# Two of eight past K pages: VectorE multiplies, ScalarE sums the heads

## The chip, the cores and the metric

The kernel runs on one core of one Trainium2 chip. The metric is the device time of one execution in microseconds. Engines are named by their roles: TensorE (PE in the profile, PEld for its weight loads), VectorE (DVE), ScalarE (ACT), GpSimd (POOL) and SyncE (SP), whose queue issues most DMAs here.

## The reference

One decoder layer is computed for a prompt of 256 tokens and for eight sample tokens that share all weights. The part that matters here is branch A for the samples: each of the eight sample queries is scored against 1024 past keys, which lie in eight pages of 128 keys in a paged pool.

```python
k_past = cache_k[l][page_table].reshape(DB, past_len, A_HEADS, A_DH)   # 8 queries, 8 pages of 128 keys, 8 heads x 128
...
s_sel = jnp.einsum('bqhd,bhqsjd->bhqsj', qf, ks) * scale
```

A score is thus a product of a key with the query, summed over the 128 columns of one head, for every key, head and query. The softmax over these scores and the sum over the V pages follow later. In the same layer the per-channel gates sigmoid(h @ w_gate) scale the projections of the three branches, and the large matrix products of that part run at the same time as the scores.

## The kernel before

Each engine has its own program, written out by hand, and semaphores tie them together. All large products are made in three matmuls of split operands. A weight unit lies in `raw` as loaded; ScalarE copies it rounded into `splitH` (`act_split`, line 520), VectorE subtracts to get the rest into `splitL` (`dve_split`, line 526), and TensorE multiplies (lines 569 to 571). VectorE's split of a unit waits for ScalarE's split of the same unit (`hi_ready`), TensorE's unit waits for VectorE's (`split_ready`), and ScalarE's split waits until TensorE has used what stood in that place of `splitH` (`unit_used`).

The scores of the past K pages are made in the stage of the first gate branch (`split_gates` with r = 0). It goes through i = 0 to 3 and c = 0 and 1, so eight half-steps, one for each sample query. In a half-step four weight units are split: units 2 and 3 of this half-step (128x1024 elements each) and units 0 and 1 of the next one (128x2048 each). In VectorE's program two pages stand behind each of these four splits (`dve_page`, line 1600): one instruction for each page and head multiplies the page's 128 columns with the query and adds them up, and a second short one writes the sum into `Sb`. After the last page of a query VectorE copies its 64 scores into the tile A_S (line 1605). Ahead of units 3 and 1 it also takes part in emptying the products from PSUM: `gate_evac_dve` scales one pair (line 1568) or multiplies by the gate (line 1574). ScalarE's program in a half-step has the four splits and, behind the second, two sigmoids (`gate_evac_act`, line 1559).

On VectorE the first half-step pair (i = 0) is written out, and the other three are a loop; on ScalarE all four are a loop. K pages are loaded by SyncE's queue into four slots of `kvA` (page g goes to slot g % 4), as soon as `kv_used` of that slot says that the page before is used.

Of the kernel before, what the change touches and what calls it, by code (L numbers as in the profile page):

```python
# [23 lines left out]
ALU = mybir.AluOpType  # L24
ACT = mybir.ActivationFunctionType
AX = mybir.AxisListType

P = 128
D_MODEL, SEQ, DEC, PAST, PAGE = 2048, 256, 8, 1024, 128
A_HEADS, A_DH, MOBA_BLOCK, MOBA_TOPK, T5_BUCKETS, T5_MAX_DIST = 8, 128, 256, 3, 32, 128  # L30
# [8 lines left out]
NPAGES = PAST // PAGE  # L39
# [56 lines left out]
def build(nc, d, o, sem, PS, block):  # L96
# [6 lines left out]
    def at(name, shape, offset, dt=F32):  # L103
        return nc.alloc_sbuf_tensor_at(name, [P, *shape], dt, offset=base + offset)
# [100 lines left out]
    kvA = at("kvA", [V_RING, BR_W], A_MID)  # L205
    qBA = at("qBA", [2, BR_W], A_MID + 16384)
    orow = at("orow", [2, 2, P], A_EV + 4 * ROWT)
    DEC_A = A_MID + 24576
    Sb = at("Sb", [2, NPAGES, A_HEADS], A_EV + 4 * ROWT)
# [19 lines left out]
    def dec_tiles(kind, where, pages, heads):  # L229

        w = DEC * pages * heads * 4
        t = {n: at(f"{kind}_{n}", [DEC, pages, heads], where + k * w) for k, n in enumerate(("S", "L"))}
        g = where + 2 * w
        for k, n in enumerate(("mp", "mx", "se", "rd", "om", "eo", "t", "x1")):
            t[n] = at(f"{kind}_{n}", [DEC, heads], g + k * DEC * heads * 4)
        g += 8 * DEC * heads * 4
        t["oS"] = at(f"{kind}_oS", [BT, DEC], g)
        t["o2"] = at(f"{kind}_o2", [BT, DEC], g + 256)
        if kind == "A":
            t["gate"] = at("A_gate", [DEC, N_BLOCKS, heads], g + 512)  # L240
            t["excl"] = at("A_excl", [DEC, N_BLOCKS, heads], g + 1536)
            t["cmp"] = at("A_cmp", [DEC, heads], g + 2560)
        return t

    DA = dec_tiles("A", DEC_A, NPAGES, A_HEADS)
# [49 lines left out]
    kv_used = [sem(f"kv_used{s}") for s in range(V_RING)]  # L295
    page_full = [sem(f"page_full{s}") for s in range(V_RING)]
    q_in = [sem(f"q_in{s}") for s in range(2)]
    qb_in = [sem(f"qb_in{s}") for s in range(2)]
    kq_ready = sem("kq_ready")
    gate_ps, sum_ps, d_sb, d_exp, d_max, d_maxall, d_logit = map(sem, (  # L300
        "gate_ps", "sum_ps", "d_sb", "d_exp", "d_max", "d_maxall", "d_logit"))
    own_ready, r_all_done, samp_sq, samp_ms, samp_var, samp_sqrt, m_done, a_done = map(sem, (
# [4 lines left out]
    s_in_place, x_kept, x_back = sem("s_in_place"), sem("x_kept"), sem("x_back")  # L307
# [59 lines left out]
    def wait_count(eng, s, n):  # L367

        if not (isinstance(n, int) and n <= 0):
            eng.wait_ge(s, n)  # L370

    def first_apart(eng, n, body):

        body(0)
        with eng.Fori(1, n) as i:
            body(i)
# [300 lines left out]
    def v_slot(k, g):  # L677
        v = NPAGES * k + g
        keys_full, keys_used = (DEC * NPAGES // 4, DKA.base // 4 + DEC * NPAGES // 4) if v % V_RING < 4 else (0, 0)
        return v % V_RING, 16 * (keys_full + v // V_RING + 1), keys_used + v // V_RING + 1  # L680
# [662 lines left out]
    DKA = Decode("A", NPAGES, A_HEADS, kvA, qBA, DA, "qa", 2 * DEC * 2, A_DH ** -0.5, oaH, oaL)  # L1343
# [246 lines left out]
    def dve_page(dve, i, c, g):  # L1590

        s = g % 4
        n0 = DKA.base // 4
        if g == 0:
            dve.wait_ge(q_in[c], i * 16 + 16)
            wait_count(dve, s_in_place, i * 2 + (c - 1))
        dve.wait_ge(page_full[s], i * 64 + 16 * (2 * c + g // 4 + 1))
        for h in range(A_HEADS):
            k = kvA[:, s, h * P:(h + 1) * P]
            last = nc.vector.tensor_tensor_reduce(k, k, qBA[:, c, h * P:(h + 1) * P], 1.0, 0.0,  # L1600
                                                  ALU.mult, ALU.add, Sb[:, c, g, h:h + 1])
        last.then_inc(kv_used[s], 1)
        if g == NPAGES - 1:
            dve.wait_ge(kv_used[s], i * 4 + (n0 + 2 * c + 2))
            nc.vector.tensor_copy(DA["S"][:, bass.ds(i * 2 + c, 1), :, :], Sb[:, c:c + 1, :, :]
                                  ).then_inc(s_in_place, 1)

    def split_gates(split, eng, r):
        on_act = split is act_split

        def body(i):
            B = i + (B_GATE + 4 * r)
            evac = (gate_evac_act if on_act else gate_evac_dve)(eng, i, r)
            for c in range(2):
                nB, n_c = (B, 1) if c == 0 else (B + 1, 0)
                for j, (b, cc, u, nk) in enumerate(((B, c, 2, 4), (B, c, 3, 4), (nB, n_c, 0, UK), (nB, n_c, 1, UK))):
                    if not on_act and j % 2:
                        evac(B, c, j // 2)
                    split(eng, b, cc, u, nk, True)
                    if on_act and j % 2:  # L1620
                        evac(B, c, j // 2)
                    if not on_act and r == 0:
                        dve_page(eng, i, c, 2 * j)
                        dve_page(eng, i, c, 2 * j + 1)
                    if r == 1 and on_act and j == 3:
                        s, _, used = v_slot(2 * i + c, NPAGES - 1)
                        act_row_copy(eng, PAST_ROWS + 2 * i + c, kv_used[s], used)
                    if r == 1 and not on_act and j == 2 and 2 * i + c:
                        dve_row_out(eng, PAST_ROWS + 2 * i + c - 1, DA["oS"], 1)

        if r == 1:
            for i in range(4):
                body(i)
            if not on_act:
                dve_row_out(eng, PAST_ROWS + DEC - 1, DA["oS"], 1)
        elif on_act or r == 2:
            with eng.Fori(0, 4) as i:
                body(i)
        else:
            first_apart(eng, 4, body)  # L1640

    STATE_ROWS, MEM_ROWS, PAST_ROWS = 0, DEC, 2 * DEC

# [17 lines left out]
    def act_row_copy(act, n, made, count):  # L1661
        act.wait_ge(made, count)
        if n >= 2:
            act.wait_ge(row_turned, n - 1)
        nc.scalar.activation(orow[:, n % 2, :, :], PS[:, row_bank(n), 0:2 * P].rearrange("p (a c) -> p a c", a=2),
                             ACT.Copy).then_inc(row_sb, 1)
# [9 lines left out]
    def dve_row_out(dve, n, out, pitch):  # L1676

        dve.wait_ge(row_turned, n + 1)
        for et in range(2):
            c0 = et * (P + pitch)  # L1680
            last = nc.vector.tensor_copy(out[:, et:BT:2, n % DEC:n % DEC + 1],
                                         PS[:, turn_bank(n), c0:c0 + 3 * (32 + 2 * pitch) + 1:32 + 2 * pitch].unsqueeze(2))
        last.then_inc(row_out, 1)
# [296 lines left out]
    def _(act):  # L1980
# [50 lines left out]
        act_turns(act, "a")  # L2031
        act_attend(act, KA)
        split_gates(act_split, act, 0)
        act_softmax(act, DKA)
        split_gates(act_split, act, 1)
        split_gates(act_split, act, 2)
        for i in range(2):
            split_body(act_split, act, B_OUT + i, act_next_h(act, 2, G_FFN2, i))
# [146 lines left out]
```

## Time and profile before

| | us |
|---|---|
| median of three runs | 3036.84 (3036.56 to 3045.53) |
| profiled execution, its own time | 3033.87 |
| span of its profile | 3031.7 |
| stage with the K pages, first split on VectorE to last score copy | 1600.13 to 1787.48, so 187.35 |

Times in rows are microseconds from the start of the span unless they stand behind "mean", which is ns. A row of the timeline has start, duration, engine, line, operation and tiles, and in brackets the idle time of that engine before it with what ended it. The duration of an instruction on VectorE or ScalarE overlaps the next one's a little, so the distance from start to start is what one costs in a row of them.

### The profile page before, as it was taken

The numbers are of one execution on the slowest core, as the hardware profiler recorded it, in microseconds if no ns is written. First come the engines' busy times: TensorE is split into PE (matmuls) and PEld (weight loads), VectorE is DVE, ScalarE is ACT, GpSimd is POOL, SyncE is SP. The second block draws the span as 40 slices with busy tenths as digits, with TensorE's granted clock in tenths as the row PEclk, the third lists the DMA queues.
The fourth block names the chain that finished last, engine by engine and source line by source line (L and its number), as shares of the span: only waits on it lengthen the run. The fifth ranks groups of instructions, "written<-read, shape, count | busy, mean of one in ns | idle before, by whom it ended". The sixth has DMA issues, their size and how long they took to land.

```text
span 3031.7 us, 52669 instructions
## 1 busy us (share of the span) xinstructions
PE 2752.4 (91%) x22299; PEld 2663.5 (88%) x22299; DVE 1568.2 (52%) x2538; ACT 1057.8 (35%) x912; POOL 27.4 (1%) x52
## 2 busy tenths in 40 slices
PE   7999999999999973878638859999999999999998
PEld 7999999999999961776628758899999999999998
DVE  4445554555566445362328874455454555455454
ACT  5433333333353332222233323333343333333344
POOL 0000000000000000000010000000000000000000
PEclk9999999999999985998879979999999999999999
DMA  7565555555566537566439969955655555555553
GB/s 225 177 229 181 183 185 181 181 184 181 159 202 197 181 102 265 179 234 221 111 69 356 329 229 320 336 180 176 206 174 181 180 181 181 180 181 183 182 160 101
DMA packets 500315, 594.36 MB, mean 196 GB/s; under 512 B 12184, under 2 KB 471192, under 8 KB 499376
## 3 DMA queue, kind: packets, MB, share of 16 engines
q1 hardware_dynamic: 485136, 559.13, 56.1%
q0 software_dynamic: 4912, 19.35, 2.3%
q10 hardware_dynamic: 10112, 13.70, 1.3%
q8 instruction: 111, 1.82, 0.3%
q14 instruction: 44, 0.36, 0.0%
HBM read 569.82 MB, written 22.32 MB: 195 GB/s over the span
## 4 chain that ended last, share of the span: by engine, by line
PE 39%; DVE 7%; DMA 2%; ACT 1%; issue 1%; POOL 0%; DVEq 0%; SPq 0%; ACTq 0%; POOLq 0%
PE PS L569 12%; PE PS L570 12%; PE PS L571 12%; DVE kvA L1600 3%; DVE splitL L526 2%; DMA scratch_t<-t5row 1%; PE PS L687 1%; DMA kvA<-cache_k 1%; ACT splitH L520 0%; DVE PS L1568 0%; DMA xT<-scratch_x 0%; PE PS L626 0%; DMA bias<-scratch_t 0%; PE PS L826 0%; ACT sqb L1303 0%
## 5 line engine op out<-in xcount | busy, mean ns | idle before, releaser
L526 DVE TENSOR_TENSOR splitL<-raw,splitH 128x2048 fp32r<-128x2048 f32 x464 | 1011.6, 2180 | 867.5 <-ACT splitH L520 848.4
L520 ACT ACTIVATE splitH<-raw 128x2048 fp32r<-128x2048 f32 x464 | 846.2, 1829 | 1547.5 <-PE PS L571 1522.4
L569 PE MATMUL PS<-hH,splitH 128*128 128x264 f32 x4608 | 1318.2, 286 | 26.9 <-DVE splitL L526 19.6
L570 PE MATMUL PS<-hL,splitH 128*128 128x264 f32 x4608 | 1310.6, 284 | 0.0
L571 PE MATMUL PS<-hH,splitL 128*128 128x264 f32 x4608 | 1309.6, 284 | 0.0
L569 PEld LDWEIGHTS PS<-hH,splitH 128*128 128x128 f32 x4608 | 873.0, 189 | 39.2 <-DVE splitL L526 24.2
L570 PEld LDWEIGHTS PS<-hL,splitH 128*128 128x128 f32 x4608 | 873.6, 190 | 0.1
L571 PEld LDWEIGHTS PS<-hH,splitL 128*128 128x128 f32 x4608 | 869.0, 189 | 0.0
L569 PE MATMUL PS<-hidH,splitH 128*128 128x264 f32 x1408 | 401.6, 285 | 0.6 <-DVE splitL L526 0.5
L570 PE MATMUL PS<-hidL,splitH 128*128 128x264 f32 x1408 | 399.0, 283 | 0.0
L571 PE MATMUL PS<-hidH,splitL 128*128 128x264 f32 x1408 | 398.6, 283 | 0.0
L569 PEld LDWEIGHTS PS<-hidH,splitH 128*128 128x128 f32 x1408 | 265.2, 188 | 1.8 <-issue 0.9
L570 PEld LDWEIGHTS PS<-hidL,splitH 128*128 128x128 f32 x1408 | 265.2, 188 | 0.2
L571 PEld LDWEIGHTS PS<-hidH,splitL 128*128 128x128 f32 x1408 | 264.0, 188 | 0.0
L1600 DVE CUSTOM_DVE_ANT_0 kvA<-kvA,qBA 128x128 f32<-128x128 f32 x512 | 111.2, 284 | 0.3 <-DMA kvA<-cache_k 0.2
L569 PE MATMUL PS<-memH,splitH 128*128 128x256 f32 x256 | 74.3, 290 | 7.7 <-DVE splitL L526 7.7
L569 PE MATMUL PS<-mgH,splitH 128*128 128x264 f32 x256 | 74.7, 292 | 2.7 <-DVE splitL L526 2.7
L571 PE MATMUL PS<-memH,splitL 128*128 128x256 f32 x256 | 73.3, 287 | 0.0
L570 PE MATMUL PS<-memL,splitH 128*128 128x256 f32 x256 | 73.3, 286 | 0.0
L570 PE MATMUL PS<-mgL,splitH 128*128 128x264 f32 x256 | 73.2, 286 | 0.0
L571 PE MATMUL PS<-mgH,splitL 128*128 128x264 f32 x256 | 73.1, 286 | 0.0
L718 DVE TENSOR_TENSOR EV<-EV,PS 128x528 f32<-128x528 f32 x44 | 31.0, 704 | 73.3 <-PE PS L571 73.3
(319 smaller groups left out, 1964.9 us busy)
## 6 DMA issues: line engine op xcount, KB each, us to landing
raw<-ffn_w SPq DMA_DIRECT2D x240, 1024.0 KB, 5.2
raw<-w_in SPq DMA_DIRECT2D x64, 1024.0 KB, 5.4
raw<-w_gate SPq DMA_DIRECT2D x48, 1024.0 KB, 7.1
kvA<-cache_k SPq DMA_DIRECT2D x64, 512.0 KB, 6.8
kvA<-cache_v SPq DMA_DIRECT2D x64, 512.0 KB, 5.5
raw<-ffn_w SPq DMA_DIRECT2D x32, 768.0 KB, 4.6
raw<-w_mem_kv SPq DMA_DIRECT2D x16, 1024.0 KB, 5.5
raw<-w_out SPq DMA_DIRECT2D x16, 1024.0 KB, 5.4
```

Of the source, the lines that this page charges most:

```text
L520: nc.scalar.activation(splitH[:, s, tiles, :], raw[:, u, 0:nk, :], ACT.Copy).then_inc(hi_ready, 1)
L526: nc.vector.tensor_tensor(splitL[:, s, tiles, :], raw[:, u, 0:nk, :], splitH[:, s, tiles, :].bitcast(F32), ALU.subtract).then_inc(split_re ...
L569: nc.tensor.matmul(out, w_hi, H[:, k, 0:n], start=first, stop=False)
L570: nc.tensor.matmul(out, w_hi, L[:, k, 0:n], start=False, stop=False)
L571: last = nc.tensor.matmul(out, w_lo, H[:, k, 0:n], start=False, stop=final)
L687: last = nc.tensor.matmul(PS[32 * j:32 * j + A_HEADS, row_bank(PAST_ROWS + k), 0:2 * P], DA["L"][:, k, g, :], kvA[:, s, 2 * j * P:2 * (j + ...
L718: nc.vector.tensor_tensor(prod, EV[:, 2 * c:2 * c + 2, :], pair(1), ALU.mult).then_inc(pair_free[1], 1)
L1600: last = nc.vector.tensor_tensor_reduce(k, k, qBA[:, c, h * P:(h + 1) * P], 1.0, 0.0, ALU.mult, ALU.add, Sb[:, c, g, h:h + 1])
```

## The change

For pages 3 and 7 of each query VectorE runs one multiplication over all 1024 columns, written back into the page's slot, and raises a new semaphore `key_prod`. ScalarE waits for it and runs one copy for each head with an accumulated output, which sums 128 columns; the last one frees the slot. The scores of a query are copied to A_S later: behind page 0 of the next query, and for the last query behind the loop.

```diff
         dve.wait_ge(page_full[s], i * 64 + 16 * (2 * c + g // 4 + 1))
+        if g % 4 == 3:
+            nc.vector.tensor_tensor(kvA[:, s, :], kvA[:, s, :], qBA[:, c, :], ALU.mult).then_inc(key_prod, 1)
+        else:
+            for h in range(A_HEADS):
+                k = kvA[:, s, h * P:(h + 1) * P]
+                last = nc.vector.tensor_tensor_reduce(k, k, qBA[:, c, h * P:(h + 1) * P], 1.0, 0.0,
+                                                      ALU.mult, ALU.add, Sb[:, c, g, h:h + 1])
+            last.then_inc(kv_used[s], 1)
+        if g == 0 and not (isinstance(i, int) and c == 0):
+            dve_scores_in_place(dve, i, c - 1)
+
+    def dve_scores_in_place(dve, i, k):
+
+        n0 = DKA.base // 4
+        for s in (2, 3):
+            dve.wait_ge(kv_used[s], i * 4 + (n0 + 2 * k + 2))
+        nc.vector.tensor_copy(DA["S"][:, bass.ds(i * 2 + k, 1), :, :], Sb[:, k % 2:k % 2 + 1, :, :]
+                              ).then_inc(s_in_place, 1)
+
+    def act_page_sums(act, i, c, g):
+
+        s = g % 4
+        act.wait_ge(key_prod, i * 4 + (2 * c + g // 4 + 1))
         for h in range(A_HEADS):
             k = kvA[:, s, h * P:(h + 1) * P]
-            last = nc.vector.tensor_tensor_reduce(k, k, qBA[:, c, h * P:(h + 1) * P], 1.0, 0.0,
-                                                  ALU.mult, ALU.add, Sb[:, c, g, h:h + 1])
+            last = nc.scalar.activation(k, k, ACT.Copy, accum_out=Sb[:, c, g, h:h + 1])
         last.then_inc(kv_used[s], 1)
-        if g == NPAGES - 1:
-            dve.wait_ge(kv_used[s], i * 4 + (n0 + 2 * c + 2))
-            nc.vector.tensor_copy(DA["S"][:, bass.ds(i * 2 + c, 1), :, :], Sb[:, c:c + 1, :, :]
-                                  ).then_inc(s_in_place, 1)
...
                     if on_act and j % 2:
                         evac(B, c, j // 2)
+                    if on_act and r == 0:
+                        if j % 2:
+                            act_page_sums(eng, i, c, 2 * j + 1)
                     if not on_act and r == 0:
                         dve_page(eng, i, c, 2 * j)
                         dve_page(eng, i, c, 2 * j + 1)
...
             first_apart(eng, 4, body)
+            dve_scores_in_place(eng, 3, 1)
```

On ScalarE this is the end of the first half-step in the body of the loop, from the second sigmoid to the first splits of the half-step behind it; a row with x8 is eight instructions, and "128x2048" are units 0 and 1, "128x1024" units 2 and 3.

```order
 L1559 ACTIVATE EV<-PS,gT 128x264
-L516 REGISTER_ALU
-L519 REGISTER_ALU
-L520 ACTIVATE splitH<-raw 128x2048
-L519 REGISTER_ALU
-L520 ACTIVATE splitH<-raw 128x2048
+L1620 REGISTER_ALU
+L1623 ACTIVATE kvA,Sb<-kvA 128x128 x8
+L516 REGISTER_ALU
+L519 REGISTER_ALU
+L520 ACTIVATE splitH<-raw 128x2048
+L519 REGISTER_ALU
+L520 ACTIVATE splitH<-raw 128x2048
```

Eight sums, which wait for VectorE's product of page 3, now stand ahead of the split of unit 0; eight more stand in the same way behind the split of unit 1.

On VectorE this is the end of page 3 in the first half-step, before the change:

```order
L526 TENSOR_TENSOR splitL<-raw,splitH 128x1024
L1600 ISA kvA,Sb<-kvA,qBA 128x128
L1600 ISA Sb 128x1
...
L526 TENSOR_TENSOR splitL<-raw,splitH 128x2048
L1600 ISA kvA,Sb<-kvA,qBA 128x128
L1600 ISA Sb 128x1
```

And here is the same place of the changed kernel:

```order
L526 TENSOR_TENSOR splitL<-raw,splitH 128x1024
L1603 ISA kvA,Sb<-kvA,qBA 128x128
L1603 ISA Sb 128x1
...
L1599 TENSOR_TENSOR kvA<-kvA,qBA 128x1024
L526 TENSOR_TENSOR splitL<-raw,splitH 128x2048
L1603 ISA kvA,Sb<-kvA,qBA 128x128
L1603 ISA Sb 128x1
```

Sixteen instructions of page 3 have become one, and the split of unit 0 stands directly behind it, with pages 4 and 5 behind that split as before.

## Rows read from the trace of the kernel before

**Rows 1.** The page's chain that ended last, shares of the span by line.

```profile
PE PS L569 12%; PE PS L570 12%; PE PS L571 12%; DVE kvA L1600 3%; DVE splitL L526 2%; DMA scratch_t<-t5row 1%; PE PS L687 1%; DMA kvA<-cache_k 1%; ACT splitH L520 0%; DVE PS L1568 0%; DMA xT<-scratch_x 0%; PE PS L626 0%; DMA bias<-scratch_t 0%; PE PS L826 0%; ACT sqb L1303 0%
```

**Rows 2.** Windows of the stage: busy us of PE, PEld, DVE, ACT, POOL; PEclk, DMA, GB/s.

```profile
1595.00:1788.00 193.00, 151.85 (x1137) 147.78 (x1136) 174.38 (x1080) 62.91 (x56) 0.00 (x0) 0.92 0.90 323
1610.00:1688.00 78.00, 66.18 (x515) 64.13 (x514) 77.31 (x474) 27.52 (x24) 0.00 (x0) 0.98 1.01 357
```

**Rows 3.** Groups by form on VectorE, 1595 to 1788: the splits of 128x1024.

```profile
L526 DVE TENSOR_TENSOR splitL<-raw,splitH 128x1024 fp32r<-128x1024 f32 x16 | 19.5, 1219 | 21.3 <-issue 11.6 <-ACT splitH L520 9.7
```

**Rows 4.** VectorE's timeline, the first query.

```profile
1600.13 1.22 DVE L526 TENSOR_TENSOR splitL<-raw,splitH 128x1024 fp32r<-128x1024 f32 x1 [9.71 <-ACT splitH L520]
...
1604.77 0.71 DVE L1568 TENSOR_TENSOR PS<-PS,rinv 128x528 f32<-128x528 f32 x1
1605.39 1.22 DVE L526 TENSOR_TENSOR splitL<-raw,splitH 128x1024 fp32r<-128x1024 f32 x1
1606.53 0.28 DVE L1600 CUSTOM_DVE_ANT_0 kvA<-kvA,qBA 128x128 f32<-128x128 f32 x1
...
1609.92 2.29 DVE L526 TENSOR_TENSOR splitL<-raw,splitH 128x2048 fp32r<-128x2048 f32 x1
1612.13 0.28 DVE L1600 CUSTOM_DVE_ANT_0 kvA<-kvA,qBA 128x128 f32<-128x128 f32 x1
...
1621.97 1.22 DVE L526 TENSOR_TENSOR splitL<-raw,splitH 128x1024 fp32r<-128x1024 f32 x1
```

**Rows 5.** VectorE's timeline, the end of the stage.

```profile
1787.28 0.20 DVE L1605 COPY A_S<-Sb 128x64 f32 x1 [0.16 <-DVE Sb L1600]
```

**Rows 6.** ScalarE's timeline, second query and the loop's turn.

```profile
1628.12 1.91 ACT L520 ACTIVATE splitH<-raw 128x2048 fp32r<-128x2048 f32 x1
...
1633.62 1.28 ACT L520 ACT_TABLE_LOAD   x1
1640.10 1.06 ACT L520 ACTIVATE splitH<-raw 128x1024 fp32r<-128x1024 f32 x1 [5.20 <-PE PS L571]
```

**Rows 7.** ScalarE's timeline, exponentials with an accumulated sum, prompt attention.

```profile
1565.99 0.40 ACT L1303 ACTIVATE sqb<-sqb,MX 128x128 f32<-128x128 f32 x1
1566.30 0.19 ACT L1303 ACTIVATION_READ_ACCUMULATOR sqb<-sqb,MX 128x1 f32 x1
1566.39 0.49 ACT L1303 ACTIVATE sqb<-sqb,MX 128x256 f32<-128x256 f32 x1
```

**Rows 8.** Groups by form on ScalarE, whole span: 128x256 with and without a bias tile.

```profile
L1303 ACT ACTIVATE sqb<-sqb,MX 128x256 f32<-128x256 f32 x16 | 8.0, 497 | 4.0 <-DVE MX L1270 3.6
...
L1069 ACT ACTIVATE rt<-rs 128x256 f32<-128x256 f32 x4 | 1.7, 416 | 2.2 <-DVE rs L1089 2.2
```

**Rows 9.** Timeline of ScalarE in the third gate branch.

```profile
2000.97 0.85 ACT L1559 ACTIVATE EV<-PS,gT 128x264 f32<-128x264 f32 x2 [4.66 <-DVE PS L1568]
2001.72 1.91 ACT L520 ACTIVATE splitH<-raw 128x2048 fp32r<-128x2048 f32 x1
...
2012.11 2.01 ACT L520 ACTIVATE splitH<-raw 128x1024 fp32r<-128x1024 f32 x2 [4.23 <-PE PS L571]
```

**Rows 10.** Timeline of VectorE in the same stretch.

```profile
2000.10 0.72 DVE L1568 TENSOR_TENSOR PS<-PS,rinv 128x528 f32<-128x528 f32 x1 [3.48 <-PE PS L571]
...
2003.66 2.29 DVE L526 TENSOR_TENSOR splitL<-raw,splitH 128x2048 fp32r<-128x2048 f32 x1 [1.72 <-ACT splitH L520]
...
2013.21 1.23 DVE L526 TENSOR_TENSOR splitL<-raw,splitH 128x1024 fp32r<-128x1024 f32 x1 [1.88 <-ACT splitH L520]
```

**Rows 11.** TensorE's timeline behind VectorE's stall at 1688.

```profile
1695.24 0.59 PE L569 MATMUL PS<-orH,splitH 128*128 128x264 f32 x1 [4.78 <-DVE splitL L526]
...
1700.68 0.42 PE L569 MATMUL PS<-orH,splitH 128*128 128x264 f32 x1
1700.90 0.42 PE L570 MATMUL PS<-orL,splitH 128*128 128x264 f32 x1
```

**Rows 12.** Windows, the same columns as rows 2, inside that stretch.

```profile
1696.00:1700.00 4.00, 4.00 (x20) 4.00 (x19) 4.00 (x28) 0.60 (x1) 0.00 (x0) 0.50 0.60 185
```

**Rows 13.** The page's DMA issues: size and median us from issue to landing.

```profile
kvA<-cache_k SPq DMA_DIRECT2D x64, 512.0 KB, 6.8
```

More of the change, by code:

```diff
@@ L298, in build @@
     qb_in = [sem(f"qb_in{s}") for s in range(2)]
-    kq_ready = sem("kq_ready")
+    kq_ready, key_prod = sem("kq_ready"), sem("key_prod")
     gate_ps, sum_ps, d_sb, d_exp, d_max, d_maxall, d_logit = map(sem, (
```

## The prediction

> **What bounds the kernel now.** Read the chain of the page first: over most of the span it is TensorE's three matmul lines, but VectorE's page instructions, line 1600, hold 3% of it, some 91 us, and the K pages' DMA 1% [rows 1]. So there is one stage that TensorE does not bound. The windows show it: from 1595 to 1788 VectorE is busy for 174.4 of 193 us, ScalarE for 62.9, and TensorE has room (151.9, counted from overlapping matmuls). In the steadiest part, 1610 to 1688, VectorE is busy for 77.3 of 78 us, and the DMA engines are full as well, with a share of 1.01 at 357 GB/s [rows 2]. VectorE's timeline gives the rhythm: the first query's work runs from 1600.13 to 1621.97, 21.84 us without a gap [rows 4]. Eight such periods are 174.7 us. The stage lasts 187.35 us, from 1600.13 to the end of the last copy at 1787.48 [rows 4, 5]. Of the 12.6 us between, 11.6 are two waits for instructions ("issue") ahead of a split [rows 3], and 1.0 is small drains and page waits. The 9.7 us in the same row lie ahead of the first split, so outside the stage.
>
> The reader is also to see what ScalarE does ahead of time. It splits unit 0 at 1628.12, while VectorE is still at the pages in front of its own split of that unit, and at the loop's turn its table load at 1633.62 lies in idle time, since the next split waits 5.20 us more for TensorE [rows 6]. ScalarE's lead is what lets VectorE run without a gap.
>
> **Part 1, what VectorE saves.** Two pages take from 1606.53 to 1609.92, so 1.70 us each [rows 4]. The new product is one f32 multiplication of 128x1024 out of SBUF into SBUF; the nearest row is the split of that shape, 1605.39 to 1606.53, 1.14 us [rows 4], or 1.22 by its busy mean [rows 3]. I take 1.14. Saved are 16 x 0.56 = 9.0 us, and 7.7 by the other row. The copy of the scores only moves, 0.2 us in either place.
>
> **Part 2, what ScalarE adds.** 16 blocks of eight sums. No Copy with an accumulated output of this size is in the trace. The nearest row is the exponential of 128x128 with an accumulated sum: 0.40 us from its start to the next start, with the read of the accumulator at 0.31 [rows 7]. It has a bias tile, which the new copy lacks; at 128x256 the instruction with a bias tile takes 497 ns and one without 416 [rows 8], so I take 0.08 off: 0.32 us for a sum, 2.56 for a block. The bounds: 0.40 (bias makes no difference), and 0.31 - 0.08 = 0.23 (reading the accumulator is hidden). Over 128 sums these are +10.2 and -11.5 us if the sums are on the path.
>
> The Trainium skill, in "VectorE: DVE Perf Modes", section on the TRN2 errata (SBUF-source operations pay a fixed extra latency per instruction), says that each small ScalarE operation pays its fixed cost again: 224 cycles plus the columns at 1.2 GHz. For 128 columns that is an estimate of 0.29 us, 2.35 for a block, with nothing said of the accumulator's read; by it the sum below would be 3.4 us smaller. This rule speaks against cutting a page into eight instructions on ScalarE, and the 0.40 us row agrees in kind.
>
> **Part 3, the new wait, on both engines.** The order of both engines shows that the sums of page 3 stand ahead of ScalarE's split of unit 0, and wait for VectorE's product. On VectorE the split of unit 0 stands directly behind that product, and waits for ScalarE's split. So nothing of the sums is hidden: VectorE has nothing to do between the product and the split, and pages 4 and 5, the gate product and the split of unit 1 are queued behind it. The same holds at page 7 with the split of unit 2 of the next half-step. ScalarE's lead is gone at two of four splits.
>
> The length of one such stall, from rows of the third gate branch, where the same handovers occur. VectorE to ScalarE: the scaling starts at 2000.10 and ScalarE's sigmoid at 2000.97; less the scaling's own 0.62 (1604.77 to 1605.39), 0.25 us [rows 4, 9, 10]. ScalarE's split to VectorE's, start to start: 1.94 us for 128x2048 (2001.72 to 2003.66) and 1.10 for 128x1024 (2012.11 to 2013.21) [rows 9, 10].
> - Behind page 3: 0.25 + 2.56 + 1.94 = 4.75 us, eight times: 38.0.
> - Behind page 7: 0.25 + 2.56 + 1.10 = 3.91 us, seven times: 27.4.
> - At three turns of ScalarE's loop the table load, 1.28 us [rows 6], now follows the sums at once and is no longer covered: 3.8.
> - Behind the last page 7 the score copy waits for the sums: 0.25 + 2.56 + 0.1 for the last accumulator read, 2.9.
>
> Together 72.1 us.
>
> **Part 4, what disappears under it.** The two issue waits of 5.8 us stand at turns of VectorE's loop, ahead of the split of unit 2 [rows 3], which is where VectorE would now wait 3.91 + 1.28 = 5.2 us anyway. The two run at the same time, so only 2 x 0.6 = 1.2 us of the 11.6 stay; should the shorter loop body need no such wait, 0.
>
> **Part 5, what stays covered.** The slot of page 3 is freed by ScalarE 1.1 us ahead of a half-step's start, and the product wants the page 1.14 + 3.5 + 0.62 + 1.14 + 1.70 = 8.1 us after the start: 9.2 us for a load that takes 6.8 when the DMA engines are full [rows 13], which they no longer are, since the period grows. SyncE's queue stands in order behind that slot, but what follows it (units 2 and 3, pages 4 and 5) waits for work of the half-step itself. Without this cover a late page would cost its lateness per query.
>
> TensorE: its unit 0 of the next half-step is ready 8.1 + 1.14 + 4.75 + 2.21 = 16.2 us after the start, its unit 1 at 22.4. The period is 21.84 - 1.12 + 4.75 + 3.91 = 29.4 us, and VectorE wants unit 1's products 4.7 us into the next, at 34.1. After the 4.78 us pause at 1695 the matmuls ran at a granted clock of 0.50, the 1.2 GHz level, 0.22 us apiece until 1700.9 [rows 11, 12]. The new pause ahead of unit 0 is as long or longer. With 5.7 us at 0.22 (26 matmuls) and the other 70 of units 0 and 1 at half of that, TensorE ends at 16.2 + 5.7 + 7.7 = 29.6, which is 4.5 us early. Covered, unless the clock stays low.
>
> **The sum.** After: 174.7 - 9.0 + 72.1 + 1.2 = 239.0 us, against 187.35: +51.7. The profiled execution took 3033.87 us, so its like after would take 3085.5; the median of the runs is 3.0 above it, 3036.84, and gives 3088.5. I predict 3088.
>
> **Rivals.**
> 1. TensorE becomes the bound of the stage. All 96 matmuls of units 0 and 1 at 0.22 take 21.1 us: done at 37.3 instead of the wanted 34.1, so 3.2 us more for each of seven handovers, +22: 3111. For it: any pause of some 5 us brought the low level [rows 11, 12], and each period now has one. Against: it had recovered by 1701, with the pause behind it.
> 2. The sums cost more: if the accumulator's read of 0.19 does not overlap the next copy, 0.32 + 0.19 + the 0.08 I took off = 0.59 us [rows 7], +34.6: 3123. Against it is the very next start at 1566.39 in that row.
> 3. The other side: ScalarE's block lies in VectorE's shadow, and only the saving counts: -9.0, and -11.6 more if the shorter loop loses its issue waits: 3016 to 3028. It decides once ScalarE can hand over its split within 0.56 us of a product. For it speaks only that ScalarE is idle for two thirds of the stage [rows 2]; against it, the order of both engines, in which the very next VectorE instruction needs ScalarE's next but eight.
> 4. No change. Even sums that cost nothing leave stalls of 8 x 2.19 + 7 x 1.35 + 3.8 + 0.4 = 31.2 us, with 6.4 of the issue waits sticking out: 174.7 - 9.0 + 31.2 + 6.4 = 203.3, +16. So this has nearly no room.
>
> **Chances and range.** The forecast (+40 to +62, by the bounds of part 2) 0.82; rival 1 0.10; rival 2 0.04; rival 3 0.02; rival 4 0.02. The forecast's own ends are 3088 - 11.5 = 3077 and 3088 + 10 = 3098; the range takes in rival 1 above, and below 3 us for the handovers: 3074 to 3112. A measurement of this kernel can tell about 0.3%, 9 us, from no change. Slower by more than that: 0.96; within: 0.02; faster: 0.02.
>
> **What the profile after would show.** VectorE idle ahead of line 526, ended by ScalarE's split, 16 times less one, 4 to 5 us each, 65 to 75 in total; ScalarE's sums starting right behind a product, 0.32 us apart; a period of 29 to 30 us; the DMA share in the stage well below 1; TensorE's granted clock lower than 0.92 in it. Wrong would be: sums that start while VectorE is still at a later instruction, idle time of VectorE ended by TensorE or by a page's DMA, or issue waits that come on top of the stalls.

## The result, and the profile after

The changed kernel takes 3082.8 us (median of 4 runs, 3081.75 to 3084.13) against 3036.7 (4 runs, 3035.82 to 3045.53): ratio 1.0147, 95% interval 1.013 to 1.0163, so 46 us slower. The forecast was 3088.

The page's chain by line, to be read beside [rows 1], has two lines of ScalarE where there was nearly nothing of it, 1% each of 3082 us.

```profile
PE PS L569 12%; PE PS L570 12%; PE PS L571 12%; DVE kvA L1603 2%; DVE splitL L526 2%; DMA scratch_t<-t5row 1%; ACT kvA L1623 1%; ACT splitH L520 1%; PE PS L687 1%; DVE kvA L1599 1%; DMA kvA<-cache_k 0%; DVE PS L1568 0%; DMA xT<-scratch_x 0%; PE PS L357 0%; PE PS L626 0%
```

The windows of the stage have the columns of [rows 2]. From 1610 to 1688 VectorE is busy for 56.4 us instead of 77.3, and the DMA engines are no longer full: 0.79 at 278 GB/s.

```profile
1595.00:1835.00 240.00, 168.07 (x1156) 163.85 (x1154) 165.08 (x840) 98.62 (x297) 0.00 (x0) 0.83 0.75 263
1610.00:1688.00 78.00, 56.93 (x379) 55.68 (x378) 56.43 (x285) 33.35 (x99) 0.00 (x0) 0.82 0.79 278
```

VectorE's timeline, to be read beside [rows 4], shows the first query: two gaps, both ended by ScalarE's split, each directly behind a product (line 1599).

```profile
1606.51 1.23 DVE L526 TENSOR_TENSOR splitL<-raw,splitH 128x1024 fp32r<-128x1024 f32 x1 [9.51 <-ACT splitH L520]
...
1615.47 1.22 DVE L1599 TENSOR_TENSOR kvA<-kvA,qBA 128x1024 f32<-128x1024 f32 x1
1621.00 2.29 DVE L526 TENSOR_TENSOR splitL<-raw,splitH 128x2048 fp32r<-128x2048 f32 x1 [4.31 <-ACT splitH L520]
...
1631.13 1.22 DVE L1599 TENSOR_TENSOR kvA<-kvA,qBA 128x1024 f32<-128x1024 f32 x1
1635.82 1.23 DVE L526 TENSOR_TENSOR splitL<-raw,splitH 128x1024 fp32r<-128x1024 f32 x1 [3.47 <-ACT splitH L520]
...
1838.29 0.20 DVE L1614 COPY A_S<-Sb 128x64 f32<-128x64 f32 x1 [2.58 <-ACT kvA L1623]
```

ScalarE's timeline has the other side. The block of page 3 begins 1.26 us after the product's start and hands over to the split eight sums later, 1616.73 to 1619.08; at the loop's turn the table load, covered in [rows 6], follows the sums at once.

```profile
1616.73 0.31 ACT L1623 ACTIVATE kvA<-kvA 128x128 f32<-128x128 f32 x1 [2.09 <-DVE kvA L1599]
1617.04 0.29 ACT L1623 ACTIVATE kvA<-kvA 128x128 f32<-128x128 f32 x1
...
1619.08 3.69 ACT L520 ACTIVATE splitH<-raw 128x2048 fp32r<-128x2048 f32 x2
...
1662.89 0.29 ACT L1623 ACTIVATE kvA<-kvA 128x128 f32<-128x128 f32 x1
1663.30 1.28 ACT L520 ACT_TABLE_LOAD   x1
1664.59 2.00 ACT L520 ACTIVATE splitH<-raw 128x1024 fp32r<-128x1024 f32 x2
```

The groups by form, 1595 to 1840, give the waits in total. The row of the smaller splits answers to [rows 3]: its idle time before was issue and the wait ahead of the stage's first split, and is now all ScalarE's.

```profile
L1623 ACT ACTIVATE kvA<-kvA 128x128 f32<-128x128 f32 x128 | 37.7, 295 | 96.1 <-DVE kvA L1599 96.1
...
L1623 ACT ACTIVATION_READ_ACCUMULATOR kvA<-kvA 128x1 f32 x128 | 23.9, 187 | 0.0
```

```profile
L1603 DVE CUSTOM_DVE_ANT_0 kvA<-kvA,qBA 128x128 f32<-128x128 f32 x384 | 84.5, 287 | 0.8 <-DMA kvA<-cache_k 0.8
L526 DVE TENSOR_TENSOR splitL<-raw,splitH 128x2048 fp32r<-128x2048 f32 x16 | 36.6, 2289 | 34.5 <-ACT splitH L520 34.5
...
L526 DVE TENSOR_TENSOR splitL<-raw,splitH 128x1024 fp32r<-128x1024 f32 x16 | 19.5, 1222 | 38.1 <-ACT splitH L520 38.1
L1599 DVE TENSOR_TENSOR kvA<-kvA,qBA 128x1024 f32<-128x1024 f32 x16 | 19.5, 1220 | 0.0
```

The stage, from the first split to the end of the last copy, is now 1606.51 to 1838.49, so 232.0 us against 187.4: +44.6. Without the 9.5 us ahead of its first split, VectorE waits 63.1 us for splits and 2.6 for the last sums. The profiled span is 50.6 us longer; the 6.0 beyond the stage's 44.6 come from ahead of it, since it starts 6.4 us later (1606.51 against 1600.13) behind work that the change doesn't touch. The reordered kernel below, with the same work, starts the stage at 1600.07, and one in which VectorE does just the work of before starts it at 1605.90, so these 6 us are not laid to the change.

### The profile page after: what moved, and what is told of

The parts are those of the page before. It is cut to its first block, busy times and chain, and to the rows that moved or that the text cites. A ratio compares the mean times of both kernels' runs of the same rounds, so it can differ in the third digit from the quotient of the medians.

```text
span 3082.3 us, 52709 instructions
## 1 busy us (share of the span) xinstructions
PE 2769.6 (90%) x22299; PEld 2678.1 (87%) x22299; DVE 1559.7 (51%) x2298; ACT 1095.5 (36%) x1168; POOL 27.4 (1%) x52
## 4 chain that ended last, share of the span: by engine, by line
PE 38%; DVE 6%; ACT 3%; DMA 2%; issue 1%; SPq 0%; POOL 0%; DVEq 0%; ACTq 0%; POOLq 0%
PE PS L569 12%; PE PS L570 12%; PE PS L571 12%; DVE kvA L1603 2%; DVE splitL L526 2%; DMA scratch_t<-t5row 1%; ACT kvA L1623 1%; ACT splitH L520 1%; PE PS L687 1%; DVE kvA L1599 1%; DMA kvA<-cache_k 0%; DVE PS L1568 0%; DMA xT<-scratch_x 0%; PE PS L357 0%; PE PS L626 0%
## 5 line engine op out<-in xcount | busy, mean ns | idle before, releaser
L1603 DVE CUSTOM_DVE_ANT_0 kvA<-kvA,qBA 128x128 f32<-128x128 f32 x384 | 84.5, 287 | 0.8 <-DMA kvA<-cache_k 0.8
L1623 ACT ACTIVATE kvA<-kvA 128x128 f32<-128x128 f32 x128 | 37.7, 295 | 96.1 <-DVE kvA L1599 96.1
```

The source lines that it names most:

```text
L1623: last = nc.scalar.activation(k, k, ACT.Copy, accum_out=Sb[:, c, g, h:h + 1])
```

## The experiments

A stage below is always from VectorE's first split to the end of the last score copy. The idle time ahead of that first split, 9.5 to 9.9 us in every kernel, is outside it.

**Sums behind the next split.** ScalarE's program does the split that VectorE needs next, and then the sums. For this its loop has the first pass written out, and the last block stands behind it.

```diff
                     if on_act and r == 0:
-                        if j % 2:
-                            act_page_sums(eng, i, c, 2 * j + 1)
+                        if j == 2:
+                            act_page_sums(eng, i, c, 3)
+                        if j == 0 and not (isinstance(i, int) and c == 0):
+                            act_page_sums(eng, i, c - 1, 7)
```

> The same work, but ScalarE runs the sums of page 3 behind its split of unit 0, and those of page 7 behind the split of unit 2 of the next half-step. Theory (the loss is only the order: VectorE's next split waits behind the sums): no stall of VectorE ended by ScalarE's split is left in the stage but the first; VectorE keeps its saving of 9.0 us, and the issue waits (11.6 us before, none in the changed kernel) stay away, so 10 to 20 us faster than before, ratio 0.993 to 0.997. Rival (the sums themselves cost, by contention with VectorE's reads or by freeing the slot late): still slower than before, idle time of VectorE ended by the page's DMA. Second rival: the K pages' DMA, whose engines were full before at 357 GB/s for a period of 21.84 us, sets the period: 0 to 10 us faster, VectorE idle ahead of line 1603 for pages.

Measured: 3026.32 us, ratio to before 0.9957 (0.9942 to 0.9971). The stage is 1600.07 to 1776.4, 176.3 us. VectorE's waits in the stage of this kernel (waiter and its line, what ended the wait, us in total, times, longest):

```profile
DVE splitL L526 <- ACT splitH L520: 9.7, 1, 9.7
DVE kvA L1603 <- DMA kvA<-cache_k: 8.3, 11, 1.6
DVE A_S L1614 <- ACT kvA L1623: 2.6, 1, 2.6
```

All 15 stalls are gone, and with them the loss: the same sums on the same engine cost no stall of VectorE when they stand behind the split. So the order is the cause. But the gain of 11.0 us in the stage isn't VectorE's 9.0, which the theory wanted on top of the issue waits: the period is still 176.3 / 8 = 22.0 us, with page waits in the place of the work saved, and 11.6 is what the issue waits were, of which none is left. The chain of waits of this kernel from 1636 to 1664 shows what holds the period (start, us, what):

```profile
1636.94 2.21 DVE splitL L526
...
1640.61 0.38 SPq L391
1641.18 8.23 DMA kvA<-cache_k
...
1651.23 1.14 DVE kvA L1599
1652.37 2.20 DVE splitL L526
...
1657.96 0.62 DVE accT L1574
1658.58 2.21 DVE splitL L526
...
1662.28 0.39 SPq L391
1662.86 8.75 DMA kvA<-cache_k
```

VectorE's split of unit 1 frees the weight slot; SyncE issues 1 MB of weights and then pages 2 and 3; page 2 lands 8.23 us later; VectorE goes on through page 2, the product, and the splits to its next split of unit 1. One turn of this ring, from page issue to page issue, is 1641.18 to 1662.86, 21.7 us; the next issues of this chain, at 1685.01, 1706.95 and 1728.95, follow 21.9 to 22.2 us apart.

The first rival, that slots come free late, is not gone either. Between 1610 and 1760 SyncE's queue stands still 14 times, 41.6 us in all, until ScalarE's sums have freed the slot for page 3 or 7; before the change it waited at this place for VectorE alone, 1.2 us at most. In this kernel the chain runs over page 2 in each of these turns, so the late slot is not what sets the period here; with the even page first, below, it shows.

**Only page 7, and only page 3.** The condition for the product and the place of the sums are cut to one page.

```diff
-        if g % 4 == 3:
+        if g == 7:
...
-                        if j % 2:
+                        if j == 3:
```

The kernel with page 3 alone has 3 and 1 in these places.

> Only page 7 of each query goes to ScalarE; page 3 stays on VectorE. Theory (each block of sums is a stall of its own): saved 8 x 0.56 = 4.5 us, seven stalls ahead of unit 2 as in the changed kernel (28.6 us idle there, and 2.6 at the end), and the two issue waits gone or covered: the stage takes 174.7 - 4.5 + 32 = 202 us, 15 us more than before, ratio 1.005. Rival (the two blocks of a query share one delay that one of them alone would also bring): about the 46 us of both, ratio 1.012 or more.

> Only page 3 of each query goes to ScalarE; page 7 stays on VectorE, so VectorE reaches the turn of its loop without a stall. Theory: eight stalls ahead of unit 0, 35 us with the handover, 4.5 us saved: 174.7 - 4.5 + 35 = 205 us for the stage. If the issue waits were only covered in the changed kernel, they come back: 217 us, 30 us more than before, ratio 1.010. Rival: they went with the shorter loop body: 205 us, 18 us more than before, ratio 1.006, and no issue wait of VectorE in the stage.

Measured: 3050.56 us, ratio 1.0036 (1.002 to 1.0051), for page 7 alone; 3055.62, ratio 1.0056 (1.004 to 1.0073), for page 3 alone. The stages are 201.2 and 206.0 us, where 202 and 205 (without issue waits) were expected. VectorE's waits in the stage with page 7 alone:

```profile
DVE splitL L526 <- ACT splitH L520: 38.1, 8, 9.6
DVE A_S L1614 <- ACT kvA L1623: 2.6, 1, 2.6
DVE kvA L1603 <- DMA kvA<-cache_k: 0.8, 2, 0.5
```

And with page 3 alone:

```profile
DVE splitL L526 <- ACT splitH L520: 44.8, 13, 9.5
DVE kvA L1603 <- DMA kvA<-cache_k: 0.6, 2, 0.3
```

The two add up. Against 187.4 the stages are +13.8 and +18.6 us; both lose the 11.6 us of issue waits, which the changed kernel loses only once, so 13.8 + 18.6 + 11.6 = 44.0 beside the 44.6 of the change. And page 3 alone, where VectorE turns its loop without a stall, has no issue wait: these waits were not covered, they went. The reordered kernel, whose VectorE program is that of the changed one, has none at its turns either. In the kernel before they were (waits from 1600 to 1788):

```profile
DVE splitL L526 <- issue: 11.6, 2, 5.9
...
DVE kvA L1600 <- DMA kvA<-cache_k: 0.2, 1, 0.2
```

From branch to branch the traces have 296 instructions of VectorE in a pass of its loop in the program before, 268 in each of these two and 238 in the changed one. That the issue waits are waits for instructions fits what the instruction queue moves (q14 in the profile's DMA part): between 1686 and 1778, from just ahead of the first turn into the last pass, 10 packets of 8 KB in the kernel before, some at each turn, and none with page 3 alone.

**Six more sums in each block.** Six copies of a tile of ones with an accumulated output, which nothing reads, stand ahead of the eight.

```diff
+        for h in range(6):
+            e = 129 * (h % 2)
+            nc.scalar.activation(EV[:, 5 + h // 2, e:e + P], ones[:, :], ACT.Copy,
+                                 accum_out=EV[:, 5 + h // 2, e + P:e + P + 1])
         for h in range(A_HEADS):
```

> Six more sums of 128 columns of a tile of ones stand ahead of the eight in each of ScalarE's 16 blocks; nothing reads them. Theory (every sum is on the path in all 16 blocks): 96 x 0.293 = 28 us more than the changed kernel, ratio to before 1.024. Rival (part of ScalarE's block lies beside other work): clearly less, down to 0 more.

Measured: 3109.22 us, ratio to before 1.0233 (1.0216 to 1.025), so 26 us above the changed kernel's median; the stage is 259.1 us, 27.1 longer. The waits of VectorE have grown from 72.6 and 2.6 us to:

```profile
DVE splitL L526 <- ACT splitH L520: 98.9, 16, 9.6
DVE A_S L1614 <- ACT kvA L1627: 4.3, 1, 4.3
```

28.0 us more of waiting for 96 more sums is 0.29 us for each: every sum is on the path, in all 16 blocks.

**The kernel before, VectorE's passes written out.** No work moves.

```diff
         else:
-            first_apart(eng, 4, body)
+            for i in range(4):
+                body(i)
```

> The kernel before, with VectorE's four passes of this stage written out instead of a loop of three; no work moves to ScalarE. Theory (the 12 us that the reordered kernel won are the issue waits at the turns of VectorE's loop, and not VectorE's saved 9.0 us): no issue wait is left, the stage takes 174.7 + 1 = 176 us, 11.6 us less than before, ratio 0.996, the same as with the reordered sums. Rival (the reordered kernel won by what VectorE no longer does): no gain, or new issue waits in the longer straight code.

Measured: 3026.76 us, ratio 0.9951 (0.9936 to 0.9967). The stage is 1605.90 to 1781.8, 175.9 us, without an issue wait:

```profile
DVE splitL L526 <- ACT splitH L520: 9.5, 1, 9.5
DVE kvA L1600 <- DMA kvA<-cache_k: 1.5, 4, 0.5
```

This is the stage of the reordered kernel (176.3) without any work on ScalarE. What the reordered kernel won is the issue waits; VectorE's saved 9.0 us brought nothing there. The 1.5 us of page waits show how near the loads already are to VectorE's own work.

**The even page ahead of the weights.** On SyncE's queue the two loads change places, once in the reordered kernel and once in the kernel before with the passes written out.

```diff
-                    sp_gate_load(sp, nr, ni, n_c, u)
                     sp_page(sp, pages[0], i4, c, 2 * u)
+                    sp_gate_load(sp, nr, ni, n_c, u)
                     sp_page(sp, pages[1], i4, c, 2 * u + 1)
```

> The kernel with the sums behind the split, and on SyncE's queue the load of the even page stands ahead of the weight unit instead of behind it. Theory (in the reordered kernel the loop from VectorE's split of unit 1 over the load of page 2, 8 us behind 1 MB of weights, to the next split of unit 1 takes the period of 22 us, so VectorE's saving is lost to page waits): page 2 lands earlier, the page waits of 8.3 us go, the period falls to VectorE's 20.7 us, the stage to 166 to 169 us, ratio 0.993. Rival (the DMA engines are full at 358 GB/s whatever the order): the weights come late instead, period 22 us, ratio 0.996.

> The kernel before, with VectorE's passes written out and the even page ahead of the weight unit, and all pages summed on VectorE. Theory: VectorE's own work, 21.6 us a query, is the bound here, so the new order of loads brings at most 1 to 2 us over the written-out kernel: stage 174 us, ratio 0.995 to 0.996; the distance to the same order with ScalarE's sums is VectorE's saved time. Rival (loads set the period): the same time as with ScalarE's sums and this order.

Measured: with ScalarE's sums 3020.66 us, ratio 0.9938 (0.9924 to 0.9951), stage 171.2 us; with all sums on VectorE 3023.24, ratio 0.9947 (0.993 to 0.9963), stage 174.8. VectorE's waits with ScalarE's sums:

```profile
DVE splitL L526 <- ACT splitH L520: 9.7, 1, 9.7
DVE kvA L1599 <- DMA kvA<-cache_k: 3.5, 7, 1.0
DVE A_S L1614 <- ACT kvA L1623: 2.6, 1, 2.6
```

And with all on VectorE:

```profile
DVE splitL L526 <- ACT splitH L520: 9.9, 1, 9.9
DVE kvA L1600 <- DMA kvA<-cache_k: 0.5, 1, 0.5
```

The new order of loads brings 5.1 us in the stage where ScalarE sums (176.3 to 171.2) and 1.1 where VectorE does (175.9 to 174.8). So the ring did take VectorE's saving, and now 3.6 us of the 9.0 show; 166 to 169 us had been expected. The rest is in the waits above: the pages that ScalarE sums (line 1599) still come late, 3.5 us, and the last block has nothing to hide behind, 2.6 us. The first has the lowest median of the kernels that do all the work; the two intervals overlap.

All seven waits are at page 3, and this kernel's chain shows why: VectorE's product of page 7, ScalarE's sums of it, the load of page 3 of the next query into the slot that they freed, and VectorE's product of that page (the chain goes on behind its first 0.05 us).

```profile
1643.96 1.15 DVE kvA L1599
...
1646.23 1.36 ACT kvA L1623 x9
...
1647.75 5.96 DMA kvA<-cache_k
...
1653.73 0.05 DVE kvA L1599
```

From the product to the load's start are 3.79 us. So the sums behind the split have a price of their own, the late slot, which is seen as soon as the even pages come in time.

**Half of each page.** In the reordered kernel the loads of the last six queries bring only the first half of a page, so heads 4 to 7 are scored against stale keys; for this SyncE's loop has its first pass written out.

```diff
-        sp.dma_start(kvA[:, s, :], d["cache_k"][bass.ds(page, 1), :, :].rearrange("a p c -> (a p) c")
+        sp.dma_start(kvA[:, s, 0:w], d["cache_k"][bass.ds(page, 1), :, 0:w].rearrange("a p c -> (a p) c")
```

> The kernel with the sums behind the split, which for six of the eight queries loads only the first half of each K page, so heads 4 to 7 are scored against stale keys; nothing else is left out. Theory (the page loads hold VectorE): with half the bytes the page waits go and the period of these queries is VectorE's 20.7 us, the stage 167 to 169 us. Rival (something else than the loads holds VectorE at 22 us): the stage stays at 176 us.

Measured: one run, 3019.3 us; stage 1603.52 to 1774.6, 171.1 us. The page waits fall from 8.3 us to 4.0, of which 1.9 lie before 1647, in the queries with full pages:

```profile
DVE kvA L1605 <- DMA kvA<-cache_k: 4.0, 5, 1.7
DVE A_S L1616 <- ACT kvA L1625: 2.6, 1, 2.6
```

So the loads did hold VectorE, but the 167 to 169 us were not reached: 2.1 us of page waits are left with half the bytes. By the chains that end at them, 0.7 and 0.2 us are the same ring (page 2, landing 7.86 and 7.54 us behind 1 MB of weights), and the 1.2 us at 1690.64 come from ScalarE: its sums of page 3 free the slot at 1679.6, and page 7, the load of the next query, a weight unit and page 0 stand in order behind it on SyncE's queue.

## Why the prediction was right

The direction, the place and the size were right; the sum's +51.7 was 7.1 us above the stage's +44.6, from terms that the traces price as follows.

- **Saved on VectorE (part 1):** 16 products of 1.22 us; VectorE's busy time in the stage fell from 174.2 to 165.4 us, 8.8 where 9.0 was forecast.
- **The sums (part 2):** 0.293 us each from start to start, not 0.32. A block is 2.35 us instead of 2.56. The estimate by the Trainium skill, "VectorE: DVE Perf Modes", section on the TRN2 errata, 0.29 us a sum, is what the trace shows, and the accumulator's read of 187 ns is hidden. This is 128 x 0.027 = 3.5 us of the excess. The 0.08 taken off for the bias tile was no clean price: the two instructions of [rows 8] also differ in their function, an exponential with an accumulated sum and a square root without one, and no run here parts these.
- **The stalls (part 3):** 4.31 and 3.47 us of idle time against 4.75 and 3.91, which count 0.08 more, since they go by starts. The rest of each difference, beside the sums, is 0.15 us, some 2 us over 15 stalls, and nearly all of it is the handover from VectorE to ScalarE: 1.26 us from start to start less the product's 1.14 are 0.12, where 0.25 was taken. The last block cost 2.6 where 2.9 was forecast, and the table load lay on the path at three turns, as forecast: the idle time of 28.6 us ahead of unit 2 is 4 x 3.47 and three times 4.9, so 1.4 us for a table load instead of 1.28. All waits for splits are 63.1 us, a little under the 65 to 75 named as a sign.
- **The issue waits (part 4):** the saving was right, the reason wrong. The step "The two run at the same time" fails: page 3 alone and the reordered kernel show no issue wait where nothing covers one. They went with the shorter loop, which the text named as the other case ("0"); this is 1.2 us of the excess.
- **What stays covered (part 5):** page waits of 0.8 us in all, and no idle time of VectorE was ended by TensorE, though the granted clock was 0.83 from 1595 to 1835. The low level did come, as rival 1 had it: behind TensorE's pauses ahead of unit 0, 6.42 us up to 1623.35 and 4.74 up to 1651.80, the granted clock was 0.50 (1622 to 1626 and 1651 to 1655), the 1.2 GHz level; later in the first of these periods, from 1637 to 1641, it was 1.00 again. TensorE was done in time all the same, and rival 1 fell.
- **Rival 2** fell with the accumulator's hidden read. **Rival 4** is settled by the written-out kernel and the reordered one: what is left of the change without its stalls is no loss.
- **Rival 3** names the condition rightly, that ScalarE must hand over its split in time, and the reordered kernel meets it. But its price was mis-sized: of "-9.0, and -11.6 more" only the second came (stage -11.0), because before the change VectorE's own 21.84 us and the ring over the page load, 21.7 us in the turn shown, were about equal: in the kernel before page 2 once came 0.2 us late already. The prediction read the full DMA engines of [rows 2] and did not ask what they would do to a faster VectorE.

What stays open: from which length VectorE's loop has its issue waits (somewhere above 268 and up to 296 instructions here, or by where it lies in memory), and what a kernel would take that loads the even page first and also frees the slots of pages 3 and 7 sooner.

## What to carry to other kernels

When half of an operation goes to an idle engine, look at what that engine's program does next and who waits for it: 37.7 us of sums on an engine that was idle for two thirds of the stage cost 45 us, and no stall when they stood one split further down. What is left then is the buffer that the slower chain frees late: look for it in the queue that loads it. An engine that is busy for 99% of a stage need not be its only bound: before counting on its saved time, go once around the ring from buffer release over the load to the next release, and compare that with its own work. Where a wait ahead of a loop's first instruction has no releaser ("issue"), writing the passes out can be worth more than moving work.

## What the runs showed that was not expected

A loop of 296 instructions on VectorE waited 5.8 us at each of its two turns, with traffic on the instruction queue; loops of 268 and 238, and the passes written out, did not wait at all. The Trainium skill, "Runtime: NRT & Kernel Launch", section on instruction fetch, tells of blocks of 256 instructions and of a stall when a taken branch goes outside the two that are held; the traces agree in kind and add the price, and the loop of 268 shows that passing 256 alone doesn't bring it.

Also, loading one page ahead of a weight unit instead of behind it cut the pages' median from issue to landing from 6.8 to 5.6 us, in the reordered kernel and the same with the even page first:

```profile
kvA<-cache_k SPq DMA_DIRECT2D x64, 512.0 KB, 6.8
```

```profile
kvA<-cache_k SPq DMA_DIRECT2D x64, 512.0 KB, 5.6
```

The DMA engines were full in both (a share of 1.00 at 358 GB/s and 1.03 at 367 from 1610 to 1688), and no split waited for a weight's load. With all sums on VectorE the same step went from 7.2 to 6.0.
